# Eight cores, two programs: first layer in full fp32 on the sample core, norm by quarters and blocks on the prompt cores

### What is the reference?

```python
for i in range(DEPTH):                                   # DEPTH = 2
    hp, hs = rmsnorm(xp, pre_norm[i]), rmsnorm(xs, pre_norm[i])
    mk_p, mv_p = project_mem(mem_prompt, mem_norm[i], w_mem_kv[i])   # rmsnorm, then 1024 -> 2 x 512
    q, k, v, qm, z = split_cols(h @ w_in[i], widths)      # for hp and for hs
    o  = sb_attend(q, k, v) if i % 2 == 0 else swa_core(q, k, v, bias, sink)
    om = softmax(qm @ mk.T * MEM_HD ** -0.5) @ mv
    u  = concat([o, om]) * silu(z)
    x  = x + rmsnorm(u @ w_out[i], post_norm[i])          # for xp and for xs
```

### What was edited?

- Sample core: layer 0 is multiplied in full float32, without a split; GpSimd has no split there, and the weight ring has 12 buffers.
- Prompt cores: `x` is loaded, squared and summed in quarters of its features; the sum is made by additions instead of one strided reduction; the scaled tokens are made in blocks of 128 tokens, and the values of the first pair of heads wait for their own block. The gain of the memory tokens is applied within the split.
- The SiLU of the memory gates and two value groups stand at other places in the lists; the last half of the output projection is multiplied first for the features that do not need the last head.
- Layer 1's weight pairs lie in 17 buffers on a prompt core (14 before) and 12 on the sample core (10 before); three of them are loaded during the heads (two and none before), and the later ones each wait for their own buffer.

```diff
@@ -125,12 +125,16 @@
 
             self.carried = PT * CHUNK
             self.carries = [(0, (d - 1) * CHUNK, (PT + 1 - d) * CHUNK) for d in range(1, PT, 2)]
-            self.early_raw = [T_OUT0 + 2 * EARLY_OUT + 2 * i for i in range(4)]
+            self.ring = 2 * RING
+            self.early_raw = [T_HEAD + 14, T_HEAD + 20, T_HEAD + 26, T_OUT0 + 2 * EARLY_OUT + 2]
+            self.raw_order = [("h", 1), ("h", 2), ("h", 3), ("h", 0), ("u", 0), ("u", 1), ("in", 2), ("in", 3), ("in", 4), ("in", 5),
+                              ("in", 0), ("in", 1)]
+
+            self.freed = {("u", 0): ("out", KT - 1), ("in", 4): ("mk", 1, 1), ("in", 5): ("mk", 1, 3),
+                          ("in", 0): ("mv", 1, MT - 1, 0), ("in", 1): ("mv", 1, MT - 1, 1)}
+            self.bias_at = ("in", 1)
 
             self.mem_again = T_HEAD + 13
-            self.once = 0
-            self.raw_ring = 10
-
             self.when = {"s": [2, 3, 4, 5, 5, 6, 7, 8], "t": [4, 4, 5, 6, 7, 7, 8, 9], "v": [5, 6, 7, 7, 8, 9, 10, 10]}
...
-            self.early_raw = [T_HEAD + 16, T_HEAD + 22] + [T_OUT0 + 2 * EARLY_OUT + 2 * i for i in range(1, 5)]
-            self.once = 2
+            self.early_raw = [T_HEAD + 14, T_HEAD + 18, T_HEAD + 22] + [T_OUT0 + 2 * EARLY_OUT + 2 * i for i in range(1, 5)]
+            self.raw_order = [("first", 0), ("first", 1), ("top", 0), ("h", 0), ("h", 1), ("h", 2), ("h", 3), ("u", 0), ("u", 1),
+                              ("u", 2), ("in", 2), ("hi", 2), ("in", 0), ("hi", 0), ("in", 1), ("hi", 1), ("v", 0)]
+            self.ring = RING
+            self.freed = {("u", 0): ("out", KT - 1), ("in", 2): ("mk", 1, MH - 1), ("in", 0): ("mv", 1, MT - 1, 0),
+                          ("in", 1): ("mv", 1, MT - 1, 1)}
+            self.bias_at = ("in", 1)
             self.mem_again = T_OUT0 + 2 * EARLY_OUT
...
-        self.vector_lo = [w for w in range(1, RING_TILES, 2) if w >= T_OUT0 + LEAD or w < (T_HEAD if past else RING)]
+        self.tok_lo_before = (0, 2 + self.vblocks)
+        self.vector_lo = [] if past else [w for w in range(1, RING_TILES, 2) if w >= T_OUT0 + LEAD or w < T_V]
...
-    ring_at = region(RING * KT * P * 4)
-    w_in = place("w_in", [RING, KT, P], ring_at)
-    w_lo = place("w_lo", [RING, KT, P], ring_at, F32R)
-    w_hi_at = region(RING * KT * P * 4)
-    w_hi = place("w_hi", [RING, KT, P], w_hi_at, F32R)
+    ring_at = region(sh.ring * KT * P * 4)
+    w_in = place("w_in", [sh.ring, KT, P], ring_at)
+    if not sh.past:
+        w_lo = place("w_lo", [RING, KT, P], ring_at, F32R)
+        w_hi_at = region(RING * KT * P * 4)
+        w_hi = place("w_hi", [RING, KT, P], w_hi_at, F32R)
...
+        def load_x(q):
+            ks = slice(q * KT // 4, (q + 1) * KT // 4)
+            sp.dma_start(x_tok[:, ks, :], a["x"][:, ks, 0:NK]).then_inc(S(f"x_in{q}"), 16)
 
         sp.dma_start(gains[:, :, :, :], a["gains"].rearrange("p (c l k) -> p c l k", c=3, l=2)).then_inc(S("gains_in"), 16)
-        load_mem()
+        load_mem_half(0)
+        load_mem_half(1)
         load_tile(0)
         load_tile(1)
+        load_x(0)
+        load_tile(2)
+        load_x(1)
         for dst, src in ((consts[:, :], a["consts"]), (sink[:, :], a["sink"]), (bt[0:NBUCKET, :], a["buckets"]), (rb[0:NBUCKET, :], a["rel_bias"])):
             sp.dma_start(dst, src).then_inc(S("consts_in"), 16)
-        sp.dma_start(x_tok[:, :, :], a["x"][:, :, 0:NK]).then_inc(S("x_in"), 16)
-        for w in range(2, LEAD):
-            load_tile(w)
+        load_tile(3)
+        load_tile(4)
+        load_tile(5)
+        load_x(2)
+        if sh.past:
+            load_x(3)
+            for w in range(RING, sh.ring):
+                load_tile(w)
 
         def load_past_mem(l):
             sp.dma_start(pmk[:, :, :], a["past_mk"][l]).then_inc(S("pm_in"), 16)
...
+            if sh.past and w in (sh.ring + 1, T_HEAD + 25):
 
                 load_past_mem(int(w > T_HEAD))
             for hd in range(SBH):
-                if sh.past and w == T_HEAD + 2 + 3 * hd + (hd >= 2):
+                if sh.past and w == T_HEAD + 2 + 3 * hd + (7 if hd >= 2 else 0):
                     load_past(hd)
-                if w == T_HEAD + 3 * hd + RING:
+                if w == T_HEAD + 3 * hd + sh.ring:
...
-                pair_used(sp, n - sh.raw_ring)
-            elif n == len(sh.early_raw):
-
-                projected(sp, ("mv", 1, MT - 1, 1))
+            if n >= len(w1):
+
+                pair_used(sp, before_in_slot(n))
+            elif sh.raw_order[n] in sh.freed:
+                projected(sp, sh.freed[sh.raw_order[n]])
             load_raw(n)
-            if n == len(sh.early_raw) + 1:
+            if n == sh.raw_order.index(sh.bias_at):
 
                 sp.wait_ge(S("bias_full"), 16)
                 for half in range(2):
                     src = a["bias_full"].rearrange("(t two) q k -> two q t k", two=2)[half]
                     sp.dma_start(bias[half * CHUNK:(half + 1) * CHUNK, 0, :, :], src).then_inc(S("bias_in"), 16)
-            if n == len(sh.early_raw) + 5 and not sh.past:
+            if n == len(w1) + 1 and not sh.past:
                 store_mem(1)
...
+            if sh.past:
+                pe.wait_ge(S(f"w_in{w % sh.ring}"), 16 * (w // sh.ring + 1))
+                return w % sh.ring
...
+            if sh.past:
+                for k in ks:
+                    i = mm(out[:, 0:n], w_in[:, s, k, :], src[:, k0 + k, cols], first and k == 0)
+                if last:
+                    finish(i, name)
+                return i
             for k in ks:
...
+                if sh.past:
+                    i = mm(out, src[0][:, k, tok], w_in[:, s:s + 2, k, :], k == 0)
+                    continue
                 mm(out, src[0][:, k, tok], w_hi[:, s:s + 2, k, :], k == 0)
                 mm(out, src[0][:, k, tok], w_lo[:, s:s + 2, k, :], False)
                 i = mm(out, src[1][:, k, tok], w_hi[:, s:s + 2, k, :], False)
             finish(i, name)
 
...
-        pe.wait_ge(S("tok_lo"), 4)
 
         def head_values(g):
             s = weight_pair(t_value(g))
             for t in range(sh.vblocks):
-                values(("v", g, t), (h[:, :, 0, :], h[:, :, 1, :]), slice(t * P, (t + 1) * P), P, s)
+                if g == 0:
+
+                    pe.wait_ge(S("tok_lo"), 2 + t + 1)
+                values(("v", g, t), (h,) if sh.past else (h[:, :, 0, :], h[:, :, 1, :]), slice(t * P, (t + 1) * P), P, s)
...
-        for g in range(V_EARLY, SBH // 2):
-            head_values(g)
+        head_values(V_EARLY)
         project_queries(0)
...
+        head_values(V_EARLY + 1)
...
-        def project_out0(m, c):
-
-            pe.wait_ge(S("u_lo_done"), UT if c else MH + KT)
-            i = project_pair(("out", m), t_out0(m, c), u, slice(0, NQ), NQ, first=c == 0, last=c == 1, k0=c * KT)
+        def project_out0(m, c, ks=range(KT), last=True):
+
+            if c == 0:
+                seen = MH + KT
+            else:
+                seen = UT if SBH - 1 - KT in ks else UT - 1
+            pe.wait_ge(S("u_done" if sh.past else "u_lo_done"), seen)
+            i = project_pair(("out", m), t_out0(m, c), u, slice(0, NQ), NQ, first=c == 0, last=c == 1 and last, k0=c * KT, ks=ks)
             if c == 0:
                 i.then_inc(S("half_used"), 1)
 
@@ -896,10 +970,13 @@
             outputs(hd)
         project_out0(3, 0)
 
+        last_head = SBH - 1 - KT
+        for m in range(2):
+            project_out0(m, 1, ks=[k for k in range(KT) if k != last_head], last=False)
         for m in range(KT):
-            for c in range(2):
-                if c or m >= EARLY_OUT:
-                    project_out0(m, c)
+            if m >= EARLY_OUT:
+                project_out0(m, 0)
...
-        def round_tokens(n, dst, src):
-
-            for half in range(2):
-                if n == 1 and half:
-                    split_hi(T_V)
-                ks = slice(half * KT // 2, (half + 1) * KT // 2)
-                act.wait_ge(S("tok_scaled"), 2 * n + half + 1)
-                A(dst[:, ks, :], src[:, ks, :], ACT.Copy).then_inc(S("tok_hi"), 1)
-
-        round_tokens(0, mh_hi, mem_gained)
+            dst = ln if dst is None else dst
+            A(dst[:, 0:cols], ln[:, 0:cols], ACT.Exp, scale=-0.5).then_inc(S("rstd_done"), 1)
+
+        def round_mem(l, half):
+
+            if sh.past:
+                return
+            act.wait_ge(S(f"mem_in{half}"), 16 * (l + 1))
+            for k in range(half * KT // 2, (half + 1) * KT // 2):
+                i = A(mh_hi[:, k, :], mt[:, k, :], ACT.Copy, scale=gains[:, 2, l, k:k + 1])
+            i.then_inc(S("tok_hi"), 1)
+
+        def square_x(q):
+
+            ks = slice(q * KT // 4, (q + 1) * KT // 4)
+            act.wait_ge(S(f"x_in{q}"), 16)
+            squares(x_sq[:, ks, :], x_tok[:, ks, :])
+
+        act.wait_ge(S("consts_r"), 1)
+        A(eps[:, :], eps[:, :], ACT.Copy).then_inc(S("consts_r"), 1)
+        act.wait_ge(S("gains_in"), 16)
...
-
```

(191 more changed lines are left out.)

165 lines of the change are left out of this document (83 added, 82 removed).

### Where does the old version spend its time?

How to read it: one execution, slowest core, us unless ns; L and a number is a source line. 1 busy time by engine, 2 the same in 40 slices (tenths; PEclk the granted TensorE clock), 3 DMA queues, 4 the chain that set the end, 5 groups by cost and what they waited for, 6 DMA issues and landing times.

```text
span 514.5 us, 8477 instructions; the slowest of 8 cores (497.8 to 514.5 us)
## 1 busy us (share of the span) xinstructions
PE 445.4 (87%) x3054; PEld 404.8 (79%) x3054; DVE 278.8 (54%) x467; ACT 177.7 (35%) x272; POOL 189.0 (37%) x79
## 2 busy tenths in 40 slices
PE   0773999996999799999999999989939999799960
PEld 0673999996799699999999999989939897466640
DVE  2796211149631756677776666674667913534312
ACT  2556022123310644544445554433363100223300
POOL 0159735447700755444445555553343000000000
PEclk9987899999799899999999999998978999989995
DMA  6983222269213653363533344468973069999931
GB/s 163 319 268 118 81 88 83 83 203 246 84 38 96 168 157 106 105 206 110 184 111 103 120 127 125 126 143 294 313 272 124 2 189 311 308 307 336 332 131 26
DMA packets 29536, 86.27 MB, mean 168 GB/s; under 512 B 5304, under 2 KB 9968, under 8 KB 29360
## 3 DMA queue, kind: packets, MB, share of 16 engines
q1 hardware_dynamic: 29488, 85.66, 53.9%
HBM read 82.18 MB, written 4.64 MB: 169 GB/s over the span
## 4 chain that ended last, share of the span: by engine, by line
PE 62%; DMA 15%; DVE 11%; SPq 5%; issue 4%; ACT 1%; POOL 0%; DVEq 0%; ACTq 0%; POOLq 0%
PE ps L653 61%; DMA prompt_w<-weights 9%; DMA prompt_w_in<-weights 3%; SPq L534 3%; DMA prompt_x_tok<-x 3%; DVE prompt_rstd L1251 2%; DVE prompt_u L1417 1%; DVE prompt_mem_silu L1374 1%; DVE prompt_sig L1372 1%; DVE prompt_mem_p L1373 1%; DVE prompt_mem_p L1372 1%; SPq L503 1%; PE ps L656 1%; DVE prompt_sig L1373 1%; DVE prompt_yT L1255 0%
## 5 line engine op out<-in xcount | busy, mean ns | idle before, releaser
L635 POOL TENSOR_TENSOR prompt_w_lo<-prompt_w_in,prompt_w_hi 128x1024 fp32r<-128x1024 f32 x75 | 188.8, 2541 | 210.2 <-ACT prompt_w_hi L1065 128.1
L653 PE MATMUL ps<-prompt_h,prompt_w_hi 128*128 128x384 f32 (+1 forms) x448 | 137.1, 379 | 4.2 <-DVE prompt_mem_q L1354 2.6
L1065 ACT ACTIVATE prompt_w_hi<-prompt_w_in 128x1024 fp32r<-128x1024 f32 x88 | 91.0, 1051 | 84.3 <-DMA prompt_w_in<-weights 84.1
L653 PE MATMUL ps<-prompt_h,prompt_w_lo 128*128 128x192 f32 (+1 forms) x352 | 102.5, 291 | 0.0
L653 PEld LDWEIGHTS ps<-prompt_h,prompt_w_hi 128*128 128x128 f32 x448 | 84.8, 192 | 12.3 <-issue 4.6
L653 PEld LDWEIGHTS ps<-prompt_h,prompt_w_lo 128*128 128x128 f32 x352 | 67.5, 192 | 4.5
L653 PE MATMUL ps<-prompt_w_hi,prompt_h 128*128 128x256 f32 x384 | 69.5, 283 | 0.0
L653 PEld LDWEIGHTS ps<-prompt_w_hi,prompt_h 128*128 128x128 f32 x384 | 60.0, 192 | 0.4 <-issue 0.4
L653 PE MATMUL ps<-prompt_w_lo,prompt_h 128*128 128x256 f32 x192 | 54.3, 283 | 0.0
L653 PE MATMUL ps<-prompt_u,prompt_w_hi 128*128 128x384 f32 x128 | 40.6, 385 | 11.2 <-DVE prompt_w_lo L1284 6.9
L653 PE MATMUL ps<-prompt_w,prompt_h 128*64 128x256 f32 (+4 forms) x320 | 37.4, 370 | 4.6 <-DMA prompt_w<-weights 4.5
(11 more groups left out here) (171 smaller groups left out, 696.0 us busy)
## 6 DMA issues: line engine op xcount, KB each, us to landing
prompt_w_in<-weights SPq DMA_DIRECT2D x88, 512.0 KB, 4.7
prompt_w<-weights SPq DMA_DIRECT2D x26, 1024.0 KB, 18.8
prompt_mem_tok<-mem SPq DMA_DIRECT2D x4, 512.0 KB, 6.6
prompt_x_tok<-x SPq DMA_DIRECT2D x1, 2048.0 KB, 14.6
bias_full<-bias_rows SPq DMA_DIRECT2D x1, 1152.0 KB
prompt_bias<-bias_full SPq DMA_DIRECT2D x2, 576.0 KB, 13.9
out_mk<-prompt_mem_kT SPq DMA_DIRECT2D x2, 512.0 KB, 13.3
out_mv<-prompt_mem_v SPq DMA_DIRECT2D x2, 512.0 KB, 15.0
```

What stands on the lines that cost most here:

```text
L635: G.tensor_tensor(w_lo[:, s, :, :], w_in[:, s, :, :], w_hi[:, s, :, :].bitcast(F32), ALU.subtract).then_inc(S("w_lo_done"), 1)
L653: return nc.tensor.matmul(out, lhs, rhs, start=start, stop=True, skip_group_check=True)
L1065: A(w_hi[:, w % RING, :, :], w_in[:, w % RING, :, :], ACT.Copy).then_inc(S("w_hi_done"), 1)
```

### How long did it take before?

| what | value |
|---|---|
| time, median of 3 runs | 513.03 us (511.78 to 523.11) |
| the profiled execution's own time | 516.17 us |
| its span on the slowest core (core 3, prompt) | 514.5 us |
| spans of the prompt cores 0 to 6 | 510.6, 504.2, 507.2, 514.5, 511.3, 506.7, 497.8 us |
| span of the sample core 7 | 509.3 us |
| mean granted clock, core 3 / core 7 | 0.948 / 0.920 |
| core 3: TensorE, VectorE, GpSimd, ScalarE busy | 445.4, 278.8, 189.0, 177.7 us |
| core 3: moved by its DMA queues | 86.27 MB, mean 168 GB/s |

### What was expected?

Slowest prompt core (514.5 us) and sample core (509.3) must both shorten; TensorE bounds a prompt core's middle, transfers and the norm its ends. Gains of 10, 10 and 3 us: 514 - 23 gives 491; predicted 490 us, range 475 to 506.

### What happened to the run time?

The edit cost 1.8% of the run time.

The changed kernel takes 522.17 us (median of 4 runs, 520.86 to 522.30); the kernel before, run beside it, 511.78 and 513.03 us. The ratio is 1.0185, 95% interval 1.015 to 1.022: slower, and whether by more than 2% the interval leaves open.

What follows compares the result with a forecast made beforehand.

Steps and rivals of the forecast that it cites:

- Gates and values taken off the chain add 3 us.: Prompt cores: gates and values taken off the chain of waits add perhaps 3 us of gain.
- The start recovers about 10 of 28 idle us.: Prompt core, first 60 us: quartered sums, splits in order of need and block-wise scaling recover about 10 of TensorE's 28 idle us.
- Pairs loaded ahead are worth about 10 us.: Prompt core, layer 1's weight pairs: three more buffers, 3 MB loaded ahead at 282 GB/s, gain about 10 us.
- The sample core.: Sample core: 16.70 us wait for layer 1's first pairs vanishes, no multiply waits for a split; core lands below 490 us.
- full float32 was to lengthen the multiplying by 13 us: Sample core, memory keys or values: 176 k-steps go from 367 ns to 440 ns each, costing 13 us.
- The strongest way to the other side: Sample core: lower clock makes the 13 us 25, pairs still late, end about 525 us; slower by over 2% given 0.06.

### Why was the prediction wrong?

Predicted were 490 us and a gain; measured were 522 us and a loss of 1.85%. The forecast took 23 us off a prompt core: 10 at the start, 10 for layer 1's weight pairs, 3 for gates and values moved off the chain. Measured on TensorE, as means over the seven prompt cores: the first values start 0.2 us sooner, layer 1 starts 13.3 us later, and layer 1 itself is 5.1 us shorter.

- **The main cause.** The change reorders lists that each engine works through strictly in turn, and on the seven prompt cores two of the new places make TensorE wait. First, the last value group was moved behind memory attention, and the four SiLUs of the memory gates (9.2 us of VectorE) ahead of the copies that free the fifth group's PSUM banks. On core 2, the slowest of the changed kernel, TensorE's waits in that stretch rose from 6.7 to 14.6 us. With both put back they fell to 7.6 us, the output projection started 6.3 us sooner, and the kernel took 517.3 us. Second, the split of layer 1's memory tokens was moved behind the seventh of eight output tiles, which the forecast put at nothing, without a reason: TensorE waited 9.5 us for it on core 2 and then began the memory keys at a granted clock of 0.50. With that put back as well, place and form together, the kernel took 513.8 us, 0.9998 of the time before (0.9961 to 1.0034), and no loss in the time is left. How the second place cost its time is shown only in part: a wait of 8.8 us came in the output projection instead, and the stage up to the memory keys stayed at 56.4 us against 57.0. The time was won behind it, 2.0 us in the memory keys and values and 1.7 us in layer 1.
- **"Gates and values taken off the chain add 3 us."** This step failed and made the larger part of the loss: with both moves undone the ratio to before fell from 1.0185 to 1.0052. It looked at what left the chain, and not at who stands behind the moved work in the same list, nor at the ring: with six buffers, the tile that ScalarE must round ahead of the fourth gate waits for the very value group that was moved behind the gates. ScalarE waited 16.53 us for it. Put back alone, the value group made the output projection start 4.3 us sooner (519.9 us in all) and the SiLUs 2.8 us (521.7 us); the SiLUs' gain was lost again in layer 1, where TensorE's granted clock was lower in that run.
- **"The start recovers about 10 of 28 idle us."** This step failed too. The split of the norm into quarters and blocks works, for on core 2 the memory projection was done at 43.9 us, where before it broke off at 43.8 us with a quarter left to do; but the values started at 56.4 us on average against 56.6 before. ScalarE rounded the second weight tile of the first value group behind all four token blocks. With that one tile moved forward the values started at 49.8 us and the kernel took about 518 us: 6.6 us were there, and one place in a list kept them.
- **"Pairs loaded ahead are worth about 10 us."** The direction was right, the size too large: layer 1 took 83.5 instead of 88.6 us. The forecast came from the 46 us that the pairs had of the chain of waits on the slowest core before. That share also holds time in which TensorE was busy: its own waits for the pairs were 6.0 us in all on that core, where layer 1 became 7.6 us shorter.
- **The sample core.** Right in direction and timid: below 490 us was forecast, 470.6 us were measured, 38.7 us less than before. One term had the wrong sign: full float32 was to lengthen the multiplying by 13 us, and TensorE's busy time fell from 427.8 to 413.1 us at a higher granted clock (0.974 against 0.920). The gain changed nothing in the total, since a prompt core ends last: with the new sample program alone the kernel took 513.35 and 514.54 us.
- **The strongest way to the other side** was laid to the sample core, at 525 us. The loss came from the prompt cores, which that rival did not consider; that the total came near its 525 us is chance.

What stays open: with all three orders put back the values and memory attention still take 117.2 us against 114.8 before, and the stage from the output projection to layer 1's memory keys 56.4 against 52.8, which hides what layer 1 wins. For the second, the trace of that run shows a chain on core 2: ScalarE waits 4.67 us for a weight tile to land, VectorE 8.21 us for ScalarE to round the memory tokens behind that tile, and TensorE 8.8 us for the rest of a weight tile behind those in VectorE's list. In the kernel before the last two waits were 7.15 and 7.7 us. Why the tiles land when they do was not tested.

The Trainium skill agrees with the way of the loss: "TensorE: Matmul & The Clock Gate", section "Architectural detail: the array is 16× 32×32, not 1× 128×128", says that ScalarE's and VectorE's queues are strictly first in, first out. This trace agrees: the copies of the moved value group, which need nothing from ScalarE, ran only at 185.3 us, behind a gate for which VectorE had waited 14.81 us.

### What carries over to other kernels?

Before a block of work is moved within an engine's list, list what stands behind it and which buffers it frees, and follow each one round: a ring of few buffers can tie the freed buffer back to the moved block itself. When a transformation is cut into blocks so that work can start early, everything that the first block's consumer needs must come ahead of the second block in every list. And size a gain in waiting by the idle time of the engine that bounds the stage, not by a share of the chain. When two runs are compared, look at the granted clock of each stage before a difference is put down to an order: here layer 1 took 83.5 or 85.8 us with the same list.

### What did the runs show of the hardware?

On core 2 of the changed kernel each of TensorE's four waits of over 6 us behind the start is followed by a stretch at half of its 2.4 GHz, so that the wait costs more than its length: the granted clock is 0.50 from 56.4 to 61.3 us (behind a wait of 12.6 us), from 150.0 to 158.0 (6.6 us), from 185.9 to 190.5 (8.0 us) and from 400.9 to 405.0 (9.5 us). The first of them (busy time by stretch; the granted clock is the third field from the end):

```profile
43.00:56.40 13.40, 0.84 (x8) 0.64 (x7) 11.85 (x30) 8.27 (x10) 5.94 (x3) 0.67 0.52 139
56.40:61.30 4.90, 4.87 (x23) 4.90 (x24) 0.00 (x0) 0.86 (x1) 4.90 (x3) 0.50 0.01 3
61.30:120.00 58.70, 58.70 (x471) 58.70 (x471) 11.93 (x32) 13.52 (x16) 28.97 (x13) 1.00 0.36 111
```

For 4.9 us the granted clock is 0.50, which is 1.2 GHz, and then 1.00. The Trainium skill, "TensorE: Matmul & The Clock Gate", section "Part 1: The HAM clock gate", says that the throttled state is the default and that activity releases it; these rows agree.

Not expected: on the sample core TensorE was busy for less time with full float32 than with the split, 413.1 us instead of 427.8, although a k-step of memory keys or values takes two records of 220 ns where it took three of 122 ns. Its mean granted clock was 0.974 instead of 0.920, and it was idle for 24 us less: the waits for rounded tiles and their rests, 34.8 us before, are gone, and 20.5 us for the first tile to land took their place. Of the 38.7 us by which the core ended sooner, 34.1 lie ahead of layer 1. The longer ring came with the float32, so the share of each is not shown.
